# Low part of the gate products moved from ScalarE to GpSimd in the gate-table stage of a decoder trunk

### Which function is being tuned?

```python
def chunk(xc):
    T = xc.shape[0]
    q = (xc @ w_query).reshape(T, PEER_HEADS, 2, PEER_HALF)
    s = jnp.einsum('thpd,hpkd->thpk', q, sub_keys).astype(jnp.float32)
    s1, i1 = lax.top_k(s[:, :, 0], PEER_TOPK)
    s2, i2 = lax.top_k(s[:, :, 1], PEER_TOPK)
    cand = (s1[..., :, None] + s2[..., None, :]).reshape(T, PEER_HEADS, PEER_TOPK * PEER_TOPK)
    cidx = (i1[..., :, None] * N_KEYS + i2[..., None, :]).reshape(T, PEER_HEADS, PEER_TOPK * PEER_TOPK)
    top, pos = lax.top_k(cand, PEER_TOPK)
    idx = jnp.take_along_axis(cidx, pos, axis=-1)
    g = jax.nn.softmax(top, axis=-1).astype(xc.dtype)
    u = expert_down[idx]
    act = jax.nn.gelu(jnp.einsum('td,thkd->thk', xc, u), approximate=False)
    vv = expert_up[idx]
    return jnp.einsum('thk,thkd->td', g * act, vv)
```

### What does the change do?

The low part of a group is no longer made by ScalarE with four activations, each with one token's column as its scale, but by GpSimd with one tensor_tensor of 128x512, the low column broadcast along the free axis. GpSimd makes the four products of a step and after the last of them the low part of the next expert block. ScalarE keeps the evictions, the gelu and the high split; `LEAD` goes. GpSimd now waits for `lo` and `rows_made`, as ScalarE did. The semaphores and rings are the same.

```diff
@@ -1744,7 +1744,6 @@
     g_hi = m.at("g_hi", [P, SD], 157, F32R)
     g_lo = m.at("g_lo", [P, SD], 160, F32R)
     DEEP = 4
-    LEAD = 2
     hot = [m.at(f"g_hot{i}", [P, 3, GT, P], kb, F32R) for i, kb in enumerate((192, 198, 44, 76))]
     hot1 = [m.at(f"g_hot1_{i}", [P, GT, P], kb, BF16) for i, kb in enumerate((204, 205, 50, 82))]
     rows_made = m.sem("g_rows_made")
@@ -1859,10 +1858,21 @@
         @block.gpsimd
         def _(pool):
             ah.rest(pool, 0, 0)
+            pool.wait_ge(lo, 1)
+            pool.wait_ge(rows_made, 2 * GTILES)
 
             def step(n, u):
-                if not last(n):
-                    ah.rest(pool, n + 1, 1 - u)
+                for y in range(GS):
+                    g = n * GS + y
+                    pool.wait_ge(hot1_d, g + 1)
+                    at_least(pool, done, g - (DEEP - 1))
+                    if not isinstance(g, int):
+                        hold(pool, t)
+                    nc.gpsimd.tensor_tensor(hot[y % DEEP][:, 2], hot1[y % DEEP][:],
+                                            cols(g_lo[:].bitcast(F32), g * GT, GT).unsqueeze(2)
+                                            .to_broadcast([P, GT, P]), ALU.mult).then_inc(hotlo_d, 1)
+                    if y == GS - 1 and not last(n):
+                        ah.rest(pool, n + 1, 1 - u)
             steps(pool, 0, STEPS, 2, step)
 
         @block.scalar
@@ -1876,21 +1886,6 @@
             act.wait_ge(copied, 6)
             nc.scalar.activation(g_hi[:], rT[:, 2], ACT.Copy).then_inc(hi, 1)
 
-            def low(g, y):
-
-                if isinstance(g, int) and g >= STEPS * GS:
-                    return
-                act.wait_ge(hot1_d, g + 1)
-                at_least(act, done, g - (DEEP - 1))
-                for c in range(GT):
-                    made = nc.scalar.activation(hot[y % DEEP][:, 2, c], hot1[y % DEEP][:, c], ACT.Copy,
-                                                scale=cols(g_lo[:].bitcast(F32), g * GT + c, 1))
-                made.then_inc(hotlo_d, 1)
-            act.wait_ge(rows_made, 2 * GTILES)
-            act.wait_ge(lo, 1)
-            for g in range(LEAD):
-                low(g, g)
-
             def step(n, q):
                 u, buf = q % 2, q // BS
                 if q % BS == 0:
@@ -1899,7 +1894,6 @@
                     ah.split(act, n + 1, 1 - u)
                 for y in range(GS):
                     g = n * GS + y
-                    low(g + LEAD, (y + LEAD) % DEEP)
                     act.wait_ge(done, g + 1)
                     tok = (q % BS) * GS * GT + y * GT
                     nc.scalar.activation(out[:, buf, :, tok:tok + GT],
```

### Where does the old version spend its time?

The page is one execution under the profiler, slowest core; times in us unless marked ns, Lnnn a source line. Parts: engine busy times, 40 slices in busy tenths (PEclk is TensorE's granted clock), DMA queues, the critical chain, the costliest instruction groups (busy, mean ns, idle before and its releaser), DMA issues. The chain is left out here.

```text
span 3778.3 us, 55045 instructions
## 1 busy us (share of the span) xinstructions
PE 3352.4 (89%) x17445; PEld 2831.3 (75%) x17445; DVE 2634.6 (70%) x5261; ACT 1176.1 (31%) x2305; POOL 1889.8 (50%) x1093
## 2 busy tenths in 40 slices
PE   4999958888967779999997899999999999999986
PEld 3888747776755568999997688887887877877864
DVE  5111136652459997777764888888888898898999
ACT  3111135542221114777775212222222122222211
POOL 3990000014133333222112777777787787777776
PEclk8999979999978889999998999999999999999997
DMA  4443120014121111444444888888888888888886
GB/s 180 132 122 107 60 57 18 12 57 145 67 75 51 51 40 69 167 167 167 162 162 184 262 279 257 271 273 256 275 268 264 272 262 268 271 256 274 267 262 222
DMA packets 407641, 662.15 MB, mean 175 GB/s; under 512 B 219840, under 2 KB 273200, under 8 KB 404920
## 3 DMA queue, kind: packets, MB, share of 16 engines
q1 hardware_dynamic: 326520, 365.64, 30.4%
q0 software_dynamic: 78656, 286.30, 22.4%
q10 hardware_dynamic: 2304, 8.39, 0.5%
HBM read 563.75 MB, written 95.45 MB: 174 GB/s over the span
## 5 line engine op out<-in xcount | busy, mean ns | idle before, releaser
L376 PE MATMUL psum<-e_u_hi,e_w_hi 128*128 128x512 f32 x1536 | 612.4, 399 | 86.3 <-DVE acc L2220 58.5
L377 PE MATMUL psum<-e_u_lo,e_w_hi 128*128 128x512 f32 x1536 | 606.6, 395 | 0.0
L378 PE MATMUL psum<-e_u_hi,e_w_lo 128*128 128x512 f32 x1536 | 605.7, 394 | 0.0
L2220 DVE TENSOR_TENSOR acc<-acc,psum 128x512 f32<-128x512 f32 x756 | 474.4, 676 | 5.0 <-PE psum L378 4.6
L2230 DVE SCALAR_TENSOR_TENSOR acc<-e_row,e_row_weights_staged,acc 128x1024 f32<-128x1024 f32 x256 | 388.1, 1516 | 83.6 <-DMA e_row<-in_expert_up,rows_of 77.9
L2225 DVE SCALAR_TENSOR_TENSOR e_row<-e_row,h_rows 128x1024 f32<-128x1024 f32 x256 | 361.4, 1421 | 104.6 <-DMA e_row<-in_expert_down,rows_of 103.3
L2344 POOL DMA_INDIRECT e_row<-in_expert_up,rows_of x256 | 350.9, 1371 | 136.6 <-DVE acc L2230 91.5
L376 PEld LDWEIGHTS psum<-e_u_hi,e_w_hi 128*128 128x128 f32 x1536 | 293.8, 191 | 165.2 <-DVE acc L2220 61.1
L2344 POOL DMA_INDIRECT e_row<-in_expert_down,rows_of x256 | 340.0, 1328 | 154.7 <-DVE e_row L2225 111.7
L2355 POOL TENSOR_TENSOR e_u_lo<-e_up,e_u_hi 128x1024 fp32r<-128x1024 f32 x128 | 368.1, 2876 | 1.3
L1297 POOL TENSOR_TENSOR ga_downT_lo<-ga_downT,ga_downT_hi 128x1024 fp32r<-128x1024 f32 x48 | 127.3, 2653 | 453.2 <-ACT ga_downT_hi L1293 453.2
(11 more groups left out here) (268 smaller groups left out, 7857.3 us busy)
## 6 DMA issues: line engine op xcount, KB each, us to landing
e_up<-in_expert_up SPq DMA_DIRECT2D x128, 512.0 KB
gate_table<-g_table SPq DMA_DIRECT2D x12, 4096.0 KB, 12.4
e_table<-gate_table SPq DMA_DIRECT2D x128, 384.0 KB
e_left<-in_expert_downT SPq DMA_DIRECT2D x60, 512.0 KB
e_left<-gelus_ahead SPq DMA_DIRECT2D x68, 384.0 KB, 5.3
ga_downT<-in_expert_downT SPq DMA_DIRECT2D x48, 512.0 KB, 4.0
gelus_ahead<-ga_gelu SPq DMA_DIRECT2D x48, 384.0 KB
pw_raw<-in_w_in SPq DMA_DIRECT2D x34, 512.0 KB, 3.8
```

What stands on the lines that cost most here:

```text
L376: nc.tensor.matmul(out, l_hi(k), r_hi(k), start=k == 0, stop=False)
L377: nc.tensor.matmul(out, l_hi(k), r_lo(k), start=False, stop=False)
L378: mm = nc.tensor.matmul(out, l_lo(k), r_hi(k), start=False, stop=k == steps - 1)
L2220: nc.vector.tensor_tensor(out, out, m.psum[:, 2 + x % BANKS], ALU.add).then_inc(acc_d, 1)
```

### How fast was the old version?

| | before |
|---|---|
| time, median of 3 (us) | 3780.13 (3776.21 to 3780.23) |
| profiled execution: time, span (us) | 3780.13, 3778.3 |
| mean granted TensorE clock | 0.949 |
| busy, share of the span | PE 89%, PEld 75%, DVE 70%, ACT 31%, POOL 50% |
| gate-table stage (1472 to 2056 us), busy us of 584 | PE 577.53, PEld 526.48, DVE 413.28, ACT 421.78, POOL 124.95 |
| the same stage: granted clock, DMA share | 0.99, 0.40 |

### What happened to the run time?

The kernel now needs 0.91% more time.

| | before | after |
|---|---|---|
| time, median of 4 (us) | 3778.99 (3776.21 to 3780.23) | 3812.21 (3811.81 to 3815.08) |
| profiled execution: span (us), clock | 3778.3, 0.949 | 3811.2, 0.951 |
| last store of the gate table issued at (us) | 2055.0 | 2087.6 |
| mean step, from GpSimd's second residual to its last (us) | (2031.9 - 1477.8) / 46 = 12.05 | (2071.2 - 1483.0) / 46 = 12.79 |

The changed kernel is slower, 1.0091 times the time of before, interval [1.0074, 1.0108], or 33 us: under 1%, but clear of the noise. That is far under the 165 us of the forecast and outside its range. The last table store is issued 32.6 us later and the span is 32.9 us longer, so all of it arose in the gate-table stage. 48 steps of 0.74 us more give 36 us.

The account below looks back on a forecast made before the run. TensorE bounds the gate table stage at 11.98 us a step; after the change VectorE plus GpSimd would, at 15.4 us. TensorE's 3.4 us wait over 48 steps gives 164 us, plus a few at the start: 3945 us, range 3885 to 4000.

Parts of the forecast that it names:

- VectorE and GpSimd take turns: Gate table stage: the two engines' times add as if they excluded each other, 9.6 us a step before, 15.4 after.
- the sum after the change: Gate table step: 7.2 + 2.4 + 5.0 + 0.8 = 15.4 us for VectorE and GpSimd, so TensorE waits 3.4 us per step.
- The four products: GpSimd's four added 128x512 products per gate table step, at 1.25 us each, add 5.0 us.
- The eight handovers: Gate table step: VectorE's ring of four must wait for GpSimd, 0.1 us each by estimate, another 0.8 us.
- The residual: GpSimd's one residual per gate table step takes 2.38 us, counted as 2.4 in the sum.
- the products might slip into VectorE's idle time: Gate table stage: if only same-shape operations block each other, TensorE sets the step, time stays 3,780 us; chance of same 0.06.
- The start of the stage: Start of the gate table stage: the first product waits behind VectorE's burst, adding a few us.
- The clock: TensorE's clock, granted at 1.00, may drop when it waits in every step, on top; why the range reaches up.
- ScalarE's saving: Gate table stage: ScalarE's 243 us saved are off the path, so nothing is won by lightening it.

### Why was the prediction right in its mechanism and wrong in its size?

**The main cause, as forecast: VectorE and GpSimd take turns, and their sum now sets the step.** The forecast added the times of the two engines as if they excluded each other. It had TensorE as the limit before (11.98 us for one of the stage's 48 steps, 12.05 measured on average), and the pair after. In the changed kernel VectorE is busy 24.00 of 24.00 us with TensorE at 22.80; the operation that meets GpSimd's product lasts 1.52 us and not 0.68, the one that meets the residual (the low part of the next expert block, which GpSimd also makes) 2.86. A group costs VectorE 2.65 us, a residual 2.18, a step 12.78 us, and 0.74 us more a step over 48 steps is 36 us, for 33 measured (1.0091, interval [1.0074, 1.0108]). With one of VectorE's three operations of a group given to ScalarE the pair ran at 10.40 us a step for the first three steps, then TensorE set the pace at 11.98, and the kernel took 3780.07 us, as before. With GpSimd's product reading 512 separate elements in place of four repeated columns it was 0.13 us longer; every step became 0.51 us longer and the kernel took 3840.17 us.

The Trainium skill, "SBUF — State Buffer", section "Who interferes with whom", says that a VectorE instruction with two SBUF inputs contends with a GpSimd instruction that reads SBUF, and that the ports which they share are "an exclusive lock". All three VectorE operations here have two SBUF inputs, and the trace agrees: 1.52 against 0.68 us.

**The step that failed is the sum after the change: 15.4 us a step, where 12.79 was measured.** Three terms were too large.

- The four products, priced at 1.25 us each, cost VectorE 0.85 each: 1.6 us a step too much. The price came from the duration in a GpSimd row (1.38 us for a subtraction of the same size) and half a residual. That row's duration holds time before GpSimd's turn began: below, it starts 0.25 us before VectorE's cast ends. With the product reading 512 separate elements its row also read 1.38 us, while VectorE lost 0.98. A better price stood in the trace of before, in VectorE's rows beside that very subtraction (GpSimd, then VectorE):

```profile
1027.38 1.38 POOL L203 TENSOR_TENSOR hT_lo<-op_n_full,hT_hi 128x512 fp32r<-128x512 f32 x1 [78.37 <-DVE hT_hi L222]
...
1026.88 0.75 DVE L222 CAST hT_hi<-op_n_full 128x512 fp32r<-128x512 f32 x2
1027.67 1.64 DVE L203 TENSOR_TENSOR hT_lo<-op_n_full,hT_hi 128x512 fp32r<-128x512 f32 x1
```

  VectorE's 128x512 operations of the gate table take 0.68 us when nothing blocks them; here one takes 1.64, so the neighbour's turn was 0.96. Four such turns would have given 3.8 and not 5.0. The remaining 0.1 a product is the column that repeats 128 times (0.98 us without it); that the other operand is bfloat16 gave nothing (3813.33 us with float32).
- The eight handovers, priced at 0.1 us each, are no cost on top: 0.8 us a step too much. The forecast had VectorE wait on a semaphore for GpSimd, but its four buffers always sufficed, and no such wait is in the trace. Whatever a handover takes is inside the 0.85 us, and that is less than the 1.00 us which a product takes of GpSimd alone (from one start to the next, with VectorE idle, six times in the run with the residual after the first product). A part of the product overlaps VectorE's work: the one at 1809.07 starts 0.27 us before VectorE's second one-hot ends.
- The residual, priced at its row's 2.38 us, costs VectorE 2.18.

Together 1.6 + 0.8 + 0.2 = 2.6 us a step, 125 of the 133 us between forecast and result. This weighed so much because the quantity that reaches the end is a difference: the pair's sum less TensorE's 12. An error of a sixth in the sum was three and a half times the true excess of 0.74.

The Trainium skill, "Perfetto Trace Analysis", section "GPSIMD Engine Instruction", calls a GpSimd span in a profile unreliable and advises to go by the spacing of instructions. This case agrees: the product's row reads 1.17 us in the changed kernel, while by spacing it takes 1.00 us alone. What it costs a busy VectorE, 0.85, is smaller still.

**That the products might slip into VectorE's idle time, at no cost, did not happen.** GpSimd's 128x512 product and its 128x1024 residual both held up VectorE's 128x512 operations (1.52 and 2.86 us in place of 0.68), and VectorE had no idle time left.

**The start of the stage added next to nothing.** The forecast had a few us there, as the first product would wait behind VectorE's first operations. TensorE's first one-hot matmul came at 1475.8 us, 1475.2 before: the first product, at 1473.80, took 1.32 us.

**The clock was named as a risk and did not move.** It was granted at 1.00 in the same stretch (1700 to 1724 us) before and after; the gaps of TensorE, 0.6 us a step, did not bring it down.

**ScalarE's saving was worth nothing, as forecast.** It was busy 421.78 us in the stage before and 201.18 after; TensorE had waited 1.8 us in all for its low parts.

**The order of GpSimd's work is not the cause.** The change put the residual behind four products, and TensorE's one long wait after the change is for the residual, 27.9 us in 45 waits, which invites moving the residual forward. Put after the first product, it took the kernel to 3828.72 us, since GpSimd then stood 187.3 us waiting for ScalarE's split, with the products behind it. With the order of the change kept and VectorE relieved of one operation in three, the loss was gone (3780.07 us). A wait names who came last, not who is the limit: the engine without gaps, VectorE, was that.

### What carries over to other kernels?

Before work is moved to GpSimd beside a busy VectorE, add the two engines' times, and compare the sum, not each of them, with the engine that limits the stage. Price the GpSimd part by what VectorE's blocked instruction loses in a trace (its duration less that of the same instruction undisturbed), not by GpSimd's own row, and do not add a cost for the change of turn that this loss already holds. Where the effect is a small difference of two large sums, give a range that an error in the price of each term would fill.

### What did the runs show of the hardware?

- A GpSimd tensor_tensor of 128x512 blocked VectorE for 0.85 us with one operand a repeated column, whether the other is bfloat16 or float32, and for 0.98 us with both operands dense (the other bfloat16); one of 128x1024 for 2.18 us.
- Taking turns added no time of its own: a product that takes 1.00 us of GpSimd alone cost VectorE 0.85 us in steady alternation, both handovers included.
- Who gets the next turn is not settled by these runs. In the changed kernel GpSimd got one after every third VectorE operation from the first group on. In the kernel before, at the start of the stage, two residuals took 13.51 us: the first was under way while VectorE passed 14 operations at 0.68 us (the first and the last of them are below), and only the next two VectorE operations, 2.84 and 2.87 us, were held up. Why GpSimd got no turn earlier was not tried.

```profile
1477.78 0.68 DVE L1853 TENSOR_TENSOR g_hot<-g_hot,g_hi 128x512 fp32r<-128x512 bf16 x1
...
1485.61 0.68 DVE L1840 TENSOR_TENSOR g_hot<-iota,g_routeT 128x512 bf16<-128x512 f32 x1
1486.21 2.84 DVE L1844 TENSOR_TENSOR g_hot<-iota,g_routeT 128x512 fp32r<-128x512 f32 x1
1488.98 2.87 DVE L1853 TENSOR_TENSOR g_hot<-g_hot,g_hi 128x512 fp32r<-128x512 bf16 x1
```
